# Expert passes of 64 or 32 tokens by expert size, and two fixed experts ahead of a table of ranks

**Trace summary.** One profiled execution on the slowest core, in us unless ns is written; L12 is line 12 of the kernel. 1 busy time (PEld: TensorE's weight loads), 2 busy tenths in 40 slices (PEclk: granted clock), 3 DMA queues, 4 the chain that ended last, 5 costly groups with the idle time before them and its releaser, 6 DMA issues.

```text
span 1451.2 us, 26669 instructions
## 1 busy us (share of the span) xinstructions
PE 1163.9 (80%) x10619; PEld 568.0 (39%) x10619; DVE 325.6 (22%) x829; ACT 319.5 (22%) x616; POOL 43.6 (3%) x114
## 2 busy tenths in 40 slices
PE   2999999995797669887788876988778876986666
PEld 1787777863243113343233421333223431331112
DVE  2044357644211011111012111121111211120012
ACT  1118873112112111111111121112111121121111
POOL 4000000030000000000000000000000000000000
PEclk9999999997799779998899997999989999997888
DMA  9744537535289999369997899958999999999991
GB/s 322 279 181 171 197 117 254 195 116 231 117 343 416 416 415 417 126 268 418 417 415 287 335 414 416 417 235 334 415 417 406 405 415 416 416 416 416 416 416 66
DMA packets 95550, 467.58 MB, mean 322 GB/s; under 512 B 8462, under 2 KB 9720, under 8 KB 59560
## 3 DMA queue, kind: packets, MB, share of 16 engines
q1 hardware_dynamic: 93040, 463.50, 79.3%
q10 hardware_dynamic: 2024, 1.72, 0.4%
q0 software_dynamic: 368, 0.57, 0.1%
HBM read 464.71 MB, written 1.05 MB: 321 GB/s over the span
## 4 chain that ended last, share of the span: by engine, by line
PE 53%; SPq 21%; DMA 13%; DVE 8%; issue 4%; ACT 1%; ACTq 0%; POOLq 0%; POOL 0%; DVEq 0%
SPq L397 21%; PE bank L949 17%; DMA ring<-in_w_up_dram 11%; PE y_ps L733 10%; PE bank L974 9%; PE y_ps L813 3%; PE bank L907 2%; PE y_ps L845 2%; PE y_ps L927 2%; DMA b_router_b<-in_b_router_dram 1%; PE bank L963 1%; DVE bd_x L1325 1%; DVE mod_add L1328 1%; DVE bd_x L1321 1%; DVE kz L1341 1%
## 5 line engine op out<-in xcount | busy, mean ns | idle before, releaser
L949 PE MATMUL bank<-ring,bd_a 128*32 128x512 f32 x3392 | 452.9, 660 | 75.9 <-DMA ring<-in_w_up_dram 73.9
L974 PE MATMUL bank<-ring,bd_a 128*32 128x256 f32 x3392 | 209.7, 393 | 47.6 <-DMA ring<-in_w_down_dram 27.9
L949 PEld LDWEIGHTS bank<-ring,bd_a 128*32 128x32 f32 x3392 | 105.1, 116 | 346.8 <-issue 169.9
L974 PEld LDWEIGHTS bank<-ring,bd_a 128*32 128x32 f32 x3392 | 111.8, 112 | 133.0 <-DMA ring<-in_w_down_dram 40.1
L733 PE MATMUL y_ps<-ring 128*128 128x256 f32 x656 | 147.7, 382 | 2.0 <-DMA ring<-in_w_in_dram 1.1
L1321 DVE TENSOR_SCALAR bd_x<-bank 128x256 f32<-128x256 f32 x53 | 22.5, 424 | 559.1 <-PE bank L949 559.1
L733 PEld LDWEIGHTS y_ps<-ring 128*128 128x128 f32 x656 | 123.0, 190 | 26.5 <-issue 9.3
L623 ACT ACTIVATE page_n<-bank 128x256 f32<-128x256 f32 x54 | 20.7, 383 | 295.6 <-PE bank L907 295.6
L1341 DVE COPY kz<-bank 128x256 f32<-128x256 f32 x53 | 22.5, 424 | 276.2 <-PE bank L986 276.2
L631 ACT ACTIVATE pT<-bank 128x256 f32<-128x256 f32 x53 | 20.3, 383 | 267.5 <-PE bank L974 267.5
L927 PE MATMUL y_ps<-pT,kz 32*128 32x256 f32 x848 | 61.3, 402 | 13.4 <-DVE kz L1341 13.4
(11 more groups left out here) (295 smaller groups left out, 896.2 us busy)
## 6 DMA issues: line engine op xcount, KB each, us to landing
ring<-in_w_up_dram SPq DMA_DIRECT2D x256, 1024.0 KB, 19.6
ring<-in_w_down_dram SPq DMA_DIRECT2D x128, 1024.0 KB, 23.1
ring<-in_w_ada_dram SPq DMA_DIRECT2D x12, 2048.0 KB, 9.6
ring<-in_w_in_dram SPq DMA_DIRECT2D x10, 2048.0 KB, 8.8
ring<-in_w_br_attn_dram SPq DMA_DIRECT2D x2, 2048.0 KB, 9.7
ring<-in_w_br_lru_dram SPq DMA_DIRECT2D x2, 2048.0 KB, 11.7
ring<-in_w_mix_out_dram SPq DMA_DIRECT2D x2, 2048.0 KB, 8.6
x_tok<-in_x_dram SPq DMA_DIRECT2D x1, 1024.0 KB, 5.4
```

The source lines that it names most:

```text
L949: ins = pe.matmul(hu[32 * c:32 * c + 32, :], xgT[:, k % 2, k // 2, :], ring[:, at, 512 * c:512 * c + 512], start=False, stop=(k == KT - 1) ...
L974: ins = pe.matmul(dn[32 * r:32 * r + 32, 0:256], actT[:, P * b + 32 * q:P * b + 32 * q + 32], ring[:, at, D * b + 256 * r:D * b + 256 * r ...
```

**Old kernel.**

| | before |
|---|---|
| median of 3 runs | 1455.25 us (1454.85 to 1466.05) |
| the profiled execution, its own time | 1453.33 us |
| its span in the profile | 1451.2 us |
| TensorE matmuls busy | 1163.9 us (80%) |
| mean granted TensorE clock | 0.925 of full speed |
| read from HBM | 464.71 MB, 321 GB/s over the span |
| first weight load after the table | 369.7 us |
| passes | 53 |
| experts by passes, from the spacing of the bias copies of GpSimd | 20 with 1, 7 with 2, 2 with 3, 2 with 4, 1 with 5 |

**Computes.**

```python
def moe_ffn(hid, w_router, b_router, w_up, b_up, w_down, b_down):
    logits = (t @ w_router + b_router).astype(jnp.float32)      # t: 256 x 1024
    top_logit, top_e = lax.top_k(logits, TOP_K)                 # 4 of 32
    gate = jax.nn.softmax(top_logit, axis=-1)
    ...
    def expert_block(args):
        hu = t_pad[tok] @ w_up[e] + b_up[e]                     # 1024 x 2048
        x_glu = jnp.minimum(hu[:, 0::2], SWIGLU_LIMIT)
        x_lin = jnp.clip(hu[:, 1::2], -SWIGLU_LIMIT, SWIGLU_LIMIT)
        act = x_glu * jax.nn.sigmoid(SWIGLU_ALPHA * x_glu) * (x_lin + 1.0)
        return act @ w_down[e] + b_down[e]                      # 1024 x 1024
    ...
    y = jax.ops.segment_sum(rows * w_rows[:, None], row_token, num_segments=N + 1)[:N]
```

**Modification.** Where an expert has more than 32 tokens, it is worked in passes of 64, each counted as two; where it has 32 or fewer, in one pass of 32, with no loop. The gather takes 64 tokens in both cases. A wide pass uses 64-column tiles of TensorE, two side by side, and 512 columns where a narrow one has 256. Slots are counted free by pass numbers, and the combine of an expert follows its down passes instead of the next expert's up pass. Experts 0 and 1 stand first and second; expert 0 and four up slots of expert 1 are loaded without the table. The other 30 are ranked, and a table gives each rank its place: ranks 0 to 5 at 5, 10, ..., 30, ranks 6 to 11 at 3, 8, ..., 28, ranks 12 to 17 at 31, 26, ..., 6, ranks 18 to 23 at 29, 24, ..., 4, and ranks 24 to 29 at 27, 22, ..., 2. The ranking tiles move to `bd_x`.

```diff
...
-ITEMS = 64
+WIDE = 64
+ITEMS = 80
...
-SPREAD = 5
+FIXED = 2
+PLACES = [FIXED + 5 * j + i for i in (3, 1, 4, 2, 0) for j in (range(6) if i % 2 else range(5, -1, -1))]
+PLACES += [1, 0]
...
-            for n in (1, 2, 3, 0):
-                b = n
-                last = max(q for q in range(L_END) if q % BAYS == b)
-                sp.wait_ge(load_used, last + 1)
-                for k in (2 * b, 2 * b + 1):
-                    sp.dma_start(ring[:, k, :], up_v[0, :, k, :]).then_inc(w_slot[k], 16)
+            def load_fixed(e, j):
+                k, _ = slot_of(e, j)
+                if j < KT:
+                    sp.dma_start(ring[:, k, :], up_v[e, :, j, :]).then_inc(w_slot[k], 16)
+                else:
+                    sp.dma_start(ring[:, k, :].rearrange("p (a f) -> p a f", a=2),
+                                 down_v[e, :, j - KT, :, :]).then_inc(w_slot[k], 16)
+            def load_bay(n):
+                sp.wait_ge(load_used, n + 1)
+                for k in (2 * (n % BAYS), 2 * (n % BAYS) + 1):
+                    load_fixed(0, k)
             sp.wait_ge(hg_ready, 1)
-            for q in range(4):
-                sp.dma_start(ring[:, 8 + q, :].rearrange("p (a f) -> p a f", a=2),
-                             down_v[0, :, q, :, :]).then_inc(w_slot[8 + q], 16)
+            for j in range(KT, PER):
+                load_fixed(0, j)
+            for n in range(L_LRU, L_MIX):
+                load_bay(n)
+            sp.wait_ge(merged, KT)
+            load_fixed(1, 1)
+            for n in range(L_MIX, L_END):
+                load_bay(n)
+            load_fixed(1, 2)
+            sp.wait_ge(u2_ready, TH)
+            load_fixed(1, 3)
+            sp.wait_ge(b_up_ready, 1)
+            sp.wait_ge(lg_done, 1)
+            load_fixed(1, 0)
             sp.wait_ge(tab_ready, 1)
+            before_this = None
             for p in range(1, E):
-                e = sp.value_load(tab[0:1, p + T_ID:p + T_ID + 1], min_val=1, max_val=E - 1)
+                before_last = before_this
+                before_this = sp.value_load(tab[0:1, p:p + 1], min_val=1, max_val=ITEMS - 3)
+                if p < FIXED:
+                    for j in range(SLOTS - PER, PER):
+                        sp.wait_ge(slot_used[j + PER - SLOTS], before_this)
+                        load_fixed(p, j)
+                    continue
+                e = sp.value_load(tab[0:1, p + T_ID:p + T_ID + 1], min_val=FIXED, max_val=E - 1)
                 for j in range(PER):
                     k, used = slot_of(p, j)
                     if used:
-                        sp.wait_ge(slot_used[k], used)
+                        held = PER * p + j - SLOTS
+                        sp.wait_ge(slot_used[held % PER], before_this if held // PER == p - 1 else before_last)
...
+            for rank, at in enumerate(PLACES):
+                ins = g.memset(place_of[:, rank:rank + 1], float(at))
...
-            with g.Fori(0, n_items) as i:
-                g.wait_ge(up_done, i + 1)
-                pick_bias(i + 1).then_inc(bsel_ready, 1)
+            with g.Fori(1, E) as p:
+                first = g.value_load(tab[0:1, bass.ds(p, 1)], min_val=1, max_val=ITEMS - 3)
+                g.wait_ge(up_done, first)
+                pick_bias(first).then_inc(bsel_ready, 1)
...
+            def gather():
                 for h in range(TH):
-                    for c in range(4):
-                        ins = pe.matmul(gathered[32 * c:32 * c + 32, :], oh[:, h, :], u2[:, h, 256 * c:256 * c + 256],
-                                        start=(h == 0), stop=(h == TH - 1), tile_position=(0, 32 * c))
-                ins.then_inc(gather_done, 1)
-            def turn_gathered(i, freed=None):
-                pe.wait_ge(xg_copied, i + 1)
-                for b in range(2):
-                    ins = pe.transpose(turned[:, P * b:P * b + P], xg_tok[:, P * b:P * b + P], ident[:, :])
-                    if b == 0 and freed is not None:
-                        ins.then_inc(freed, 1)
-                ins.then_inc(xgT_done, 1)
-            def combine(i):
-                pe.wait_ge(rows_ready, i + 1)
-                pe.wait_ge(ohgT_ready, i + 1)
-                for h in range(TH):
-                    for r in range(4):
-                        part = slice(32 * r, 32 * r + 32)
-                        ins = pe.matmul(y_ps[:, r, 256 * h:256 * h + 256], ohgT[part, P * h:P * h + P], rows[part, :],
-                                        start=False, stop=False, skip_group_check=True)
+                    for j in range(2):
+                        ins = pe.matmul(bank[7][64 * j:64 * j + 64, :], oh[:, h, :], u2[:, h, 512 * j:512 * j + 512],
+                                        start=(h == 0), stop=(h == TH - 1))
+                return ins
...
+            def up_one(p, k):
+                at, use = slot_of(p, k)
+                pe.wait_ge(w_slot[at], 16 * use + 16)
+                for c in range(4):
+                    ins = pe.matmul(hu[32 * c:32 * c + 32, :], xgT[:, k % 4, k // 4, 0:CAP],
+                                    ring[:, at, 512 * c:512 * c + 512], start=False, stop=(k == KT - 1),
+                                    skip_group_check=True, tile_position=(0, 32 * c))
+                return ins
+            def up_two(p, k):
+                at, use = slot_of(p, k)
+                pe.wait_ge(w_slot[at], 16 * use + 16)
+                for c in (0, 2, 1, 3):
+                    f = c // 2
+                    ins = pe.matmul(bank[4 + c % 2][64 * f:64 * f + 64, :], xgT[:, k % 4, k // 4, :],
+                                    ring[:, at, 512 * c:512 * c + 512], start=False, stop=(k == KT - 1),
+                                    skip_group_check=True)
+                return ins
...
+            def down_two(p, q):
+                at, use = slot_of(p, KT + q)
+                pe.wait_ge(w_slot[at], 16 * use + 16)
+                for j in (2 * q, 2 * q + 1):
+                    off = P * (j % 4) + WIDE * (j // 4)
+                    for cc in range(2):
+                        ins = pe.matmul(dn[64 * cc:64 * cc + 64, :], actT[:, off:off + WIDE],
+                                        ring[:, at, D * (j % 2) + 512 * cc:D * (j % 2) + 512 * cc + 512],
+                                        start=(j == 0), stop=(j == KT - 1))
+                return ins
...
+            def combine_two():
+                for h in range(TH):
+                    for u in range(2):
+                        for cc in range(2):
+                            part = slice(64 * cc, 64 * cc + 64)
+                            ins = pe.matmul(y_ps[:, 2 * cc + u, 256 * h:256 * h + 256], ohgT[part, P * h:P * h + P],
+                                            rows[part, 256 * u:256 * u + 256], start=False, stop=False,
+                                            skip_group_check=True)
+                return ins
...
+            def expert(p):
+                first, end = items_at(pe, p)
+                pe.wait_ge(bsel_ready, p + 1)
+                with pe.If(first + 1 < end):
+                    with pe.Fori(first, end, 2) as i:
+                        bias_two()
+                        pe.wait_ge(xg_ready, i + 1)
+                        for k in range(KT):
+                            up_two(p, k).then_inc(slot_used[k], 2)
+                        pe.wait_ge(oh_ready, i + 3)
+                        gather().then_inc(gather_done, 2)
+                        pe.wait_ge(act_ready, i + 2)
+                        turn_act(4).then_inc(actT_done, 2)
+                        pe.wait_ge(xg_copied, i + 3)
+                        turn_gathered().then_inc(xgT_done, 2)
+                        pe.wait_ge(act_stored, i + 2)
+                    with pe.Fori(first, end, 2) as i:
+                        pe.wait_ge(actT_ready, i + 2)
+                        for q in range(4):
+                            down_two(p, q).then_inc(slot_used[KT + q], 2)
+                        pe.wait_ge(ohg_ready, i + 2)
+                        turn_hot().then_inc(ohgT_done, 2)
+                        pe.wait_ge(rows_ready, i + 2)
+                        pe.wait_ge(ohgT_ready, i + 2)
+                        combine_two().then_inc(comb_done, 2)
+                with pe.Else():
+                    bias_one()
+                    pe.wait_ge(xg_ready, first + 1)
+                    for k in range(KT):
+                        up_one(p, k).then_inc(slot_used[k], 1)
+                    pe.wait_ge(oh_ready, first + 2)
+                    gather().then_inc(gather_done, 1)
+                    pe.wait_ge(act_ready, first + 1)
+                    turn_act(2).then_inc(actT_done, 1)
+                    pe.wait_ge(xg_copied, first + 2)
+                    turn_gathered().then_inc(xgT_done, 1)
+                    pe.wait_ge(actT_ready, first + 1)
+                    for q in range(4):
+                        down_one(p, q).then_inc(slot_used[KT + q], 1)
```

(218 more changed lines are left out.)

96 lines of the change are left out of this document (35 added, 61 removed).

**Outcome.** The edit cost 4.2% of the run time.

The changed kernel takes 1521.87 us (median, 1520.73 to 1523.61) where the kernel before took 1459.84 us beside it: ratio 1.042, 95% interval 1.037 to 1.048, so slower by about 62 us.

What follows compares the result with a forecast made beforehand. Weight loads and the passes of experts with several, which hold the ring, were taken to set the pace: 1455 - 50 (hold) + 3 (first expert) - 14 (end) = 1394, plus 4 for waits: 1398 us, between 1378 and 1425.

Steps and rivals of the forecast that it cites:

- Fixing a second expert moves 4 MB ahead of the table, but the ring then waits for expert 0 as before: Start of the expert stage: loading more ahead of the table was given no gain in the sum.
- a 3-pass expert pays half a pass more: Expert stage: experts with 3 or 5 narrow passes pay for half a pass more, about 14 us.
- 3 us for expert 0: Start of the expert stage: the 3-pass first expert gives back 3 us of the 50 us gain.
- a wide pass costs what two narrow ones cost: TensorE passes: a 64-token pass costs two 32-token passes less some waits, estimated 30 us instead of 32.
- the heavy experts' hold of the ring: From slice 17 on, passes hold the weight-load ring, about 80 us of missing transfer; the change was to save 50 us.
- a stall at one expert: Expert stage: in the changed kernel the ring stalls at the 5-pass expert only, about 30 us.
- The end: After the last load: a light last expert leaves about 15 us instead of 29, 14 us less.
- The named way to a slower end: TensorE: 64-wide matmuls not side by side, 18 wide passes of some 55 us, about 1650 us; slower by over 1%: 0.10.

**Why the prediction was wrong.**

The prediction was 1398 us, faster by about 4%; the time is 1521.87 us, slower by 4%. Below, a light expert has 32 tokens or fewer and a heavy one more. The main cause of the outcome is one that no term of the sum had: the choice at run time on TensorE between two long bodies, one for light and one for heavy experts. With the body for each place written into the program and nothing else changed, the kernel took 1466.35 us, 55 us less; with one expert fixed at the head of the order in place of two, the same edit was worth 61 us (1498.89 to 1437.49). The compare-and-branch that makes the choice took 99.5 us in 44 executions, up to 6.2 us in one, and sits in waits that the profile puts down to "issue". With the two bodies exchanged the waits moved from the light experts to the heavy ones and the time stayed at 1521.33 us, so it is the jump that is paid, not a body. The Trainium skill, page "Runtime: NRT & Kernel Launch", section "Instruction fetch mechanics", states it: "A taken branch whose target isn't in the current 2-page window forces a DMA fetch of the target page before execution can continue". By that rule a jump waits wherever its target lies outside the two pages held. The trace agrees: 19 of the 32 jumps taken stood for over 1 us. The fetches are seen in it too. The instruction queue moved 1.47 MB in 90 packets of 16 KB, against 52 packets without the bodies that aren't run, and its packets lie inside the waits: one from 575.6 to 576.7 us inside the branch that stands from 573.7 to 578.1 us, and one from 581.5 to 582.6 us inside the wait that follows, to 584.0 us. Each time TensorE goes on 1.4 us after the packet's end. The weight loads lengthen the wait: of the six conditions that wait just after a jump over the Else that waited too, five took 4.3 to 4.4 us with loads at 404 GB/s or more, and the one that fell where no load moved took 1.7 us. No run changed the loads alone.

Step by step:

- "Fixing a second expert moves 4 MB ahead of the table, but the ring then waits for expert 0 as before" sized only the loads. It never asked how large expert 1 is. It has 71 tokens and so is two wide passes, behind an expert of 86 tokens that is two as well: TensorE works on the two from 383 to 515 us while the ring stands mostly full, at 164 GB/s from 372 to 515 us. With expert 1 ranked again the kernel took 23 us less (1498.89 us), and without the jumps 29 us less. The prediction had seen that a 3-pass expert pays half a pass more; it booked 3 us for expert 0 and nothing for the second. Expert 0 alone cost more than 3 us: with the bodies written in and one fixed expert, TensorE is done with it and starts the up matmuls of the next one at 449.8 us, where the kernel before starts them at 428.4 us, and the bandwidth at the start misses 54 us of transfer against 33, so 21 us.
- That a wide pass costs what two narrow ones cost was right. Its up matmuls take 13.7 us at full clock for 8 slices against 3.43 us for 4 slices of a narrow pass, which is the same per token, and the whole pass of a heavy expert took 32.1 us (541.39 to 573.53), not the estimated 30, against 32 for two narrow ones. With the bodies written in, one fixed expert and the old places of the ranks, the passes of 64 and 32 tokens took as long as the kernel before (1456.17 us, ratio 0.998).
- That the heavy experts' hold of the ring would cost 50 us less is the term of the sum that failed in size. With the jumps and the second fixed expert undone, the bandwidth behind the start still misses 69 us of transfer against 80 before, so 11 us came of the 50. That kernel took 1437.49 us: the new table and the passes together gave only 19 to 20 us (against 1456.17 us for the passes in the old order, and 1457.18 us for the kernel before), and that includes the end. The forecast counted a stall at one expert; a heavy expert with two wide passes holds TensorE for 66 us or so (expert 0: 383 to 449 us), and a light one takes 16.6 us, so it catches up only about 13 us of the 30 us of a load (an estimate from these figures).
- The end came out as forecast: 14.3 us follow the last load, 15 were predicted, 29 before.
- The named way to a slower end, wide matmuls one behind the other, didn't happen, as the 13.7 us above show; the slower end came by the jumps and by the second fixed expert.

**What to carry to other kernels.**

A choice at run time is priced by how far it jumps, not by the compare: of the jumps over bodies of some 19 KB (an estimate from the packets), 19 of 32 stood for a fetch of instructions, 4 to 6 us each while the weight loads ran. It is read in the profile as "issue" idle time in front of a body's first instruction and as a long compare-and-branch. Keep skipped bodies short (the kernel before skipped parts of an expert and paid 27 us in all), or put the choice into the program, as the kernel with written-in bodies does for one set of inputs; putting it into data or loop counts was not tried, though the branches of the loops themselves took 0.25 us at most. And before fixing an item of unknown size at the head of a balanced order, look at its size: an order that starts with two heavy items has nothing to spread them with.

**What the runs showed of the hardware.**

The waits cost more than their length, because TensorE's clock falls in them. In the changed kernel, windows over the two waits of the light expert at place 4 of the order, which follows a heavy one, and over the up pass after them (stretch, its us, PE, PEld, DVE, ACT and POOL busy, PEclk, DMA share, GB/s):

```profile
573.50:584.00 10.50, 0.43 (x7) 0.14 (x7) 0.20 (x1) 0.50 (x1) 0.00 (x0) 0.74 1.02 416
584.00:593.40 9.40, 9.40 (x66) 2.56 (x67) 0.00 (x0) 0.00 (x0) 0.00 (x0) 0.75 0.91 348
```

And over the same up pass in the kernel with a body written in for each place:

```profile
564.40:571.30 6.90, 6.90 (x70) 1.74 (x60) 0.00 (x0) 0.19 (x1) 0.00 (x0) 1.00 1.03 417
```

Over the 10.5 us with 0.43 us of matmuls the granted clock goes from 1.0 (573.7 to 578.1 us) to 0.5 (578.6 to 584.0 us). It averages 0.75 over the pass, 0.5 (1.2 GHz) up to 588 us and 1.0 (2.4 GHz) from 590 us, and the pass takes 9.4 us; after a busy stretch the clock is 1.0 and the pass takes 6.9 us. So of the 12.8 us that this expert lost (29.46 against 16.63 us), 10.1 are waits and 2.5 are clock.

A pair "heavy, then light" can pay more than once. At place 4 one wait stands at the branch and one behind the first four matmuls of the body that was jumped to, with nothing to wait for in the program between them. The trace has one packet of the instruction queue in each, the second 4.8 us behind the first. In 6 of the 11 such pairs the jump over the Else, at the end of the heavy body, stood for 5.7 to 6.0 us, and the condition after it waited again.

A fetch took longer while the weight loads ran. Two of these six conditions in the changed kernel, one under the loads and one in a stretch where no load moved (the same columns):

```profile
786.26:790.56 4.30, 0.00 (x0) 0.00 (x0) 0.00 (x0) 0.00 (x0) 0.00 (x0) 0.50 1.04 417
1048.76:1050.47 1.71, 0.00 (x0) 0.00 (x0) 0.00 (x0) 0.00 (x0) 0.00 (x0) 0.50 0.00 0
```

The packet itself took 1.0 and 1.1 us in the two, and TensorE went on 1.5 and 1.4 us after its end. What differs is its start: 3.2 us and 0.7 us after the end of the jump before. In the kernel with one fixed expert two such conditions with at most 4 GB/s took 1.5 and 2.0 us.
